# Trailing means by doubled sums on DVE, and the pooled and attention rows first in chunk 0's out-projection

## The chip, the core and the metric

One core of a Trainium2 chip runs the program. The metric is the device time of one execution in microseconds (us). TensorE is called PE here, VectorE DVE, ScalarE ACT, GpSimd POOL, and SyncE, which issues all transfers, SP.

## What is computed

One encoder layer on 2048 tokens of 1024 channels, in float32. The change touches the mixer:

```python
h = x @ w_in                                   # 1024 -> 1408: 384 value, 384 gate, 384 pool, 256 query
a = silu(layer_norm(causal_depthwise_conv(a_val * sigmoid(a_gate), width 31)))
p = pool_mixer(p_in, pool_w, pool_scale)       # 4 groups of 96 channels, windows 2, 4, 8, 16
mo = softmax attention of 4 heads from q into 256 memory tokens
y = concatenate([a, p, mo]) @ w_out            # then x = layer_norm(alpha * x + y), then a gated MLP

# pool_mixer, group g with window w:
d = win_sum / min(t + 1, w) - u                # trailing mean over w frames minus the frame
p_g = (d @ pool_w[g]) * scale
```

## The kernel before

Every float32 product is made of three fp32r matmuls (high and low parts of both operands: hi*hi, hi*lo, lo*hi; `exact_parts`). ACT makes a high part by a copy, DVE the low part by a subtraction; most names end in `_hi` and `_lo`. Two blocks follow each other, with a barrier of all engines between them.

**Projection** (`project_phase`). The tokens come in four chunks of 512. For each chunk PE makes 11 tiles of 128 outputs (tiles 0 to 5 are value and gate in turn, 6 to 8 the pool input, 9 and 10 the queries), 24 matmuls of 512 columns a tile, in `project`. ACT evacuates (`evacuate`), DVE multiplies value and gate (`gate`), SP stores the rows to DRAM by phases of eight tokens (`store_gated`, `store_rest`). Beside chunk c, DVE and PE normalise and turn the tokens of chunk c+1 (`norms`, `lows`, `turn`). Chunk 3 has no next chunk: in it DVE already builds bands and splits the first inputs of the next block (`opening.conv_band`, `opening.pair_lo`), through the tuple `Opening`.

**Mixing** (`mixing_phase`). Depthwise filters are matmuls against bands: 16 channels by 8 phases stand on the 128 partitions, and a lag of 8 tokens is a shift of one column. Channels come in pairs of groups. Conv pairs 0 to 11 take 30 matmuls of 256 columns each. Pool pairs 12 to 23 do the trailing means the same way: two matmuls of 512 columns (high and low part of the input) for each of 2, 2, 2 and 3 lags (`POOL_LAGS`), against 0/1 bands that POOL builds. POOL then corrects the first frames (`edge_link`), and SP stores the result. Between the pairs the lists of each engine (`if m == ...`) place preparation: keys and values of the memory, `fold(b)`, which multiplies the pool weights into the pooled rows of w_out for column half b, scores, softmax and attention of chunks 0 and 1 (256 tokens each), and the splitting of the w_out rows (`wout_hi`, `wout_lo`, in the order `wo_order`). Chunk 0's out-projection then runs in the order conv rows, attention rows, pooled rows; the pooled rows of chunk 0 are loaded only when all pairs are stored:

```python
store_pair(NP - 1)
for s in g_stored:
    sp.wait_ge(s, 16 * NP // 4)
load_chunk(sp, 0, 0, CT, 2 * CT, mc_loaded[0])
```

A loop over the remaining chunks follows, `chunk(c, s, before)`; its first step for PE is `scores(2, 0)` (L1067), then the out-projection of chunk 1 (L1134). Behind it lies the MLP (`ffn_phase`), which the change does not touch.

Of the kernel before, what the change touches and what calls it, by code (L numbers as in the profile page):

```python
# [11 lines left out]
P = 128  # L12
# [55 lines left out]
POOL_LAGS = (2, 2, 2, 3)  # L68
CONV_GROUPS = D_CONV // GROUP
POOL_GROUPS = D_POOL // GROUP  # L70
CONV_PAIRS = CONV_GROUPS // 2
PAIRS_ALL = CONV_PAIRS + POOL_GROUPS // 2
TAP_COLS = LAGS * PHASES
TAPS_FIRST = 5
ORDER = list(range(PAIRS_ALL))


def project_phase(nc, a, x0_d, cp_d, mix_d, used, at, banks, opening):
# [9 lines left out]
    COLS = (512, 512, 384)  # L88
    with ExitStack() as ctx:
# [15 lines left out]
        tp, wb = banks[:, 0:2, :], banks[:, 2:8, :]  # L105

        x_loaded = [sem(f"x_loaded{i}") for i in range(RING)]
# [54 lines left out]
        def _(sp):  # L162
# [31 lines left out]
            def store_rest(c):  # L194
                sp.wait_ge(evac, c * JT + 3 * CT)
                for t in range(CT):
                    sp.dma_start(phases_of(c, D_CONV + t * P), pb[:, t, :].rearrange("p (u q) -> p u q", u=TT)).then_inc(pin_stored, 16)
                if c + 1 < NCH:
                    sp.wait_ge(evac, (c + 1) * JT)
                    store_queries(sp, c)  # L200
# [19 lines left out]
            for c in range(NCH):  # L220
                if c + 1 == NCH:
# [3 lines left out]
                    opening.load_taps(sp)  # L225
                for t in range(CT):
                    if c + 1 < NCH:
                        store_x0((c + 1) * TT + t)
                    store_gated(c, t)
                    if c + 1 == NCH and t == 0:  # L230
                        sp.wait_ge(glu_stored[0], 16 * NCH)
                        for m in range(4):
                            opening.load_pair(sp, m)
                if c + 1 < NCH:
                    store_x0((c + 1) * TT + 3)
# [3 lines left out]
                store_rest(c)  # L239
            for s in glu_stored:  # L240
                sp.wait_ge(s, 16 * NCH)
            sp.wait_ge(pin_stored, 16 * NCH * CT)

        @block.gpsimd
        def _(pool):
# [4 lines left out]
            for n in range(SEQ // P):  # L250
# [4 lines left out]
                pool.tensor_tensor(s[:, 14:15], s[:, 13:14], half[:, 0:1], ALU.pow).then_inc(ln_rstd, 1)  # L255
            pool.wait_ge(x0_stored[0], 16 * len(range(0, SEQ // P, RING)))
            pool.wait_ge(tp_ready, 2 * SEQ // P)
            opening.block_mask(pool)

        @block.tensor  # L260
        def _(pe):
# [14 lines left out]
            def project(c, n):  # L276
                done = c * JT + n
                if n == 0:
                    pe.wait_ge(lo_done, 2 * TT * (c + 1))
# [47 lines left out]
            for c in range(NCH):  # L327
                for n in range(JT):
# [6 lines left out]
        def _(act):  # L335
# [12 lines left out]
            def evacuate(c, n):  # L348
                done = c * JT + n
# [33 lines left out]
            for c in range(NCH):  # L383
                for n in range(JT):
# [6 lines left out]
                    if c + 1 == NCH and n == 0:  # L391
# [7 lines left out]
        def _(dve):  # L399
# [38 lines left out]
            def gate(c, t):  # L438
                dve.wait_ge(evac, c * JT + 2 * t + 2)
# [7 lines left out]
            def norms(c, u):  # L447
                if c < NCH:
                    layer_norm(c * TT + u)
                    layer_norm_end(c * TT + u)  # L450

# [20 lines left out]
            for c in range(NCH):  # L472
# [14 lines left out]
                if c + 1 == NCH:  # L487
# [15 lines left out]
                    dve.wait_ge(proj, JT * c + 8)  # L503
# [6 lines left out]
                lows(c + 1, 0)  # L510
                norms(c + 1, 2)
                lows(c + 1, 1)
                gate(c, 1)
                norms(c + 1, 3)
                lows(c + 1, 2, 3)
                gate(c, 2)
                lows(c + 1, 4, 5, 6, 7)
# [3 lines left out]
def mixing_phase(nc, a, x0_d, cp_d, mix_d, x1_d, xop_d, h_d, wdt_d, part_d, out, used):  # L521
# [10 lines left out]
    NG = CONV_GROUPS + POOL_GROUPS  # L532
    NP = PAIRS_ALL
    LEAD = max(LAGS, max(POOL_LAGS)) - 1
    QS = SEQ // PHASES
    with ExitStack() as ctx:
# [20 lines left out]
        counts = at("pool_counts", 84992, [P, 8, PHASES])  # L557
        lead_x = at("pool_edge_x", 85248, [P, PAIRS_ALL - CONV_PAIRS, 2, 2])
        cb = at("conv_bias", 85440, [P, CONV_GROUPS])
# [2220 lines left out]
```

## Time and profile before

| | |
|---|---|
| median of 3 runs | 1909.91 us (1909.63 to 1911.79) |
| the profiled execution | 1909.76 us, its span 1908.1 us |
| projection | 0 to 272 us |
| conv pairs, pool pairs and their preparation | 273 to 378 us |
| chunk 0's out-projection | 378 to 406 us |
| loop over the other chunks | from 407 us |
| PE busy over the span | 1855.0 us (97%) |
| DVE, ACT, POOL busy | 1476.0, 947.1, 203.3 us |

The span counts from the first instruction; 1.66 us of the execution lie around it. Times of rows are microseconds from the span's start. A matmul's duration in the timeline overlaps the next one's; the distance from start to start is what it costs in a stream. All later work waits for PE to come through, so a microsecond that PE loses before the loop is one of the total, if it stays lost.

### The profile page before, as it was taken

The numbers are of one execution on the slowest core, as the hardware profiler recorded it, in microseconds if no ns is written. First come the engines' busy times: TensorE is split into PE (matmuls) and PEld (weight loads), VectorE is DVE, ScalarE is ACT, GpSimd is POOL, SyncE is SP. The second block draws the span as 40 slices with busy tenths as digits, with TensorE's granted clock in tenths as the row PEclk, the third lists the DMA queues.
The fourth block names the chain that finished last, engine by engine and source line by source line (L and its number), as shares of the span: only waits on it lengthen the run. The fifth ranks groups of instructions, "written<-read, shape, count | busy, mean of one in ns | idle before, by whom it ended". The sixth has DMA issues, their size and how long they took to land.

```text
span 1908.1 us, 26331 instructions
## 1 busy us (share of the span) xinstructions
PE 1855.0 (97%) x8754; PEld 1546.3 (81%) x8754; DVE 1476.0 (77%) x1939; ACT 947.1 (50%) x1612; POOL 203.3 (11%) x307
## 2 busy tenths in 40 slices
PE   7999999799999899999999999999999999999998
PEld 6888888688888688888888688888888787888886
DVE  6633237879998988888888987878778868667998
ACT  3111125757664655555556656565656435225231
POOL 1211022300000022121220021000000000000111
PEclk9999999999999999999999999999999999999999
DMA  6532235555445643434344342212124658647643
GB/s 232 188 110 72 72 105 164 191 162 190 146 155 201 236 144 132 143 132 143 132 143 177 134 153 102 97 70 95 71 94 155 225 210 288 219 156 274 210 172 115
DMA packets 171932, 296.14 MB, mean 155 GB/s; under 512 B 11729, under 2 KB 106193, under 8 KB 171857
## 3 DMA queue, kind: packets, MB, share of 16 engines
q1 hardware_dynamic: 171856, 295.18, 44.3%
q8 instruction: 42, 0.69, 0.1%
q14 instruction: 34, 0.27, 0.0%
HBM read 189.23 MB, written 105.91 MB: 155 GB/s over the span
## 4 chain that ended last, share of the span: by engine, by line
PE 68%; DVE 9%; ACT 3%; DMA 3%; issue 2%; SPq 1%; POOL 0%; DVEq 0%; ACTq 0%; POOLq 0%
PE banks L2262 19%; PE banks L2259 19%; PE banks L2256 19%; PE banks L1134 6%; DVE mov_lo L2476 2%; DVE sta_lo L2472 1%; PE banks L1162 1%; DVE up_and_out L2510 1%; DVE up_and_out L2507 1%; PE banks L1116 1%; DMA mov_raw<-x_operands 1%; PE banks L1067 1%; ACT mov_hi L2333 1%; DMA mix_in<-mix_scratch 1%; PE banks L1098 1%
## 5 line engine op out<-in xcount | busy, mean ns | idle before, releaser
L2256 PE MATMUL banks<-mov_hi,sta_hi 128*128 128x512 f32 x1848 | 498.0, 390 | 7.4 <-DVE up_and_out L2499 2.0
L2262 PE MATMUL banks<-mov_lo,sta_hi 128*128 128x512 f32 x1848 | 497.4, 390 | 2.9 <-DVE mov_lo L2476 2.7
L2259 PE MATMUL banks<-mov_hi,sta_lo 128*128 128x512 f32 x1848 | 496.8, 389 | 2.7 <-DVE sta_lo L2472 2.6
L2256 PEld LDWEIGHTS banks<-mov_hi,sta_hi 128*128 128x128 f32 x1848 | 345.6, 188 | 84.0 <-DVE up_and_out L2499 3.3
L2262 PEld LDWEIGHTS banks<-mov_lo,sta_hi 128*128 128x128 f32 x1848 | 346.0, 188 | 78.3 <-DVE mov_lo L2476 6.9
L2259 PEld LDWEIGHTS banks<-mov_hi,sta_lo 128*128 128x128 f32 x1848 | 346.5, 188 | 76.5 <-DVE sta_lo L2472 4.4
L2326 ACT ACTIVATE sta_hi<-sta_raw 128x512 fp32r<-128x512 f32 (+1 forms) x340 | 197.6, 611 | 130.9 <-PE banks L2262 94.9
L2472 DVE TENSOR_TENSOR sta_lo<-sta_raw,sta_hi 128x512 fp32r<-128x512 f32 (+1 forms) x340 | 223.5, 672 | 34.2 <-ACT sta_hi L2326 32.2
L2355 ACT ACTIVATE half_sums<-banks 128x512 f32<-128x512 f32 x68 | 40.7, 598 | 175.1 <-PE banks L2262 175.1
L288 PE MATMUL banks<-x0t_hi,win_hi 128*128 128x512 f32 x320 | 126.5, 395 | 0.0
L288 PE MATMUL banks<-x0t_hi,win_lo 128*128 128x512 f32 x320 | 124.8, 390 | 0.0
L288 PE MATMUL banks<-x0t_lo,win_hi 128*128 128x512 f32 x320 | 124.6, 389 | 0.0
L2510 DVE SCALAR_TENSOR_TENSOR up_and_out<-up_and_out,ffn_conv_w 128x1024 f32<-128x1024 f32 x88 | 113.1, 1285 | 11.2 <-DVE up_and_out L2507 5.3
L2503 DVE TENSOR_TENSOR up_and_out<-banks,half_sums 128x512 f32<-128x512 f32 x44 | 30.4, 691 | 115.9 <-PE banks L2262 115.9
L2403 ACT ACTIVATE up_and_out<-up_and_out,ffn_conv_b,ffn_conv_w 128x1024 f32<-128x1024 f32 x88 | 109.6, 1245 | 18.3 <-ACT up_carry L2386 7.8
L2507 DVE SCALAR_TENSOR_TENSOR up_and_out<-up_and_out,ffn_conv_w 128x1024 f32<-128x1024 f32 x88 | 112.5, 1278 | 0.0
L2346 ACT ACTIVATE half_sums<-banks 128x512 f32<-128x512 f32 x68 | 40.6, 598 | 141.1 <-PE banks L2262 136.8
L1134 PE MATMUL banks<-wout_hi,mix_hi 128*128 128x512 f32 x240 | 95.7, 399 | 1.0 <-DVE mix_lo L1648 1.0
L1134 PE MATMUL banks<-wout_hi,mix_lo 128*128 128x512 f32 x240 | 93.6, 390 | 0.0
L1134 PE MATMUL banks<-wout_lo,mix_hi 128*128 128x512 f32 x240 | 93.5, 390 | 0.0
L2472 DVE TENSOR_TENSOR sta_lo<-sta_sums,sta_hi 128x512 fp32r<-128x512 f32 (+1 forms) x136 | 90.7, 667 | 0.0
L2476 DVE TENSOR_TENSOR mov_lo<-mov_raw,mov_hi 128x2048 fp32r<-128x2048 f32 (+1 forms) x35 | 76.0, 2177 | 12.4 <-ACT mov_hi L2333 12.4
(244 smaller groups left out, 2651.2 us busy)
## 6 DMA issues: line engine op xcount, KB each, us to landing
sta_raw<-in_w_up SPq DMA_DIRECT2D x88, 512.0 KB, 4.1
hidden_scratch<-up_and_out SPq DMA_DIRECT2D x44, 512.0 KB, 2.6
y_scratch<-up_and_out SPq DMA_DIRECT2D x16, 1024.0 KB, 7.6
sta_raw<-hidden_scratch SPq DMA_DIRECT2D x32, 512.0 KB, 4.7
up_and_out<-y_scratch SPq DMA_DIRECT2D x16, 1024.0 KB, 4.8
x_operands<-x_operands_out SPq DMA_DIRECT2D x56, 256.0 KB, 4.3
mov_raw<-x_operands SPq DMA_DIRECT2D x14, 1024.0 KB, 7.6
mov_raw<-in_w_down SPq DMA_DIRECT2D x44, 256.0 KB, 4.7
```

What stands on the lines that cost most here:

```text
L288: last = pe.matmul(wb[:, done % 6, :], w, x, start=(k == 0 and i == 0), stop=(k == KT - 1 and i == 2))
L1134: last = pe.matmul(ps_y[:, b, :], w, x, start=(k == 0 and i == 0), stop=(k == KT - 1 and i == 2))
L2256: pe.matmul(psum, sa_hi[j][:, k, :], mv_hi[j][:, k, :], start=(start and k == 0), stop=False, skip_group_check=True)
L2259: pe.matmul(psum, sa_lo[j][:, k, :], mv_hi[j][:, k, :], start=False, stop=False, skip_group_check=True)
L2262: last = pe.matmul(psum, sa_hi[j][:, k, :], mv_lo[j][:, k, :], start=False, stop=(stop and k == m - 1), skip_group_check=True)
L2326: act.activation(sa_hi[j][:, 0:PAIRS[b.st], :], held(b, j), ACT.Copy).then_inc(sta_hi[j], 1)
L2355: act.activation(u[:, 1, :], ps[:, 2 + b.r, :], ACT.Copy).then_inc(u4, 1)
L2403: act.activation(cv[:, w, :], ub[:, w, 0:HT], ACT.Identity, scale=fw[:, w, bass.ds(b.i, 1), 0], bias=fb[:, w, bass.ds(b.i, 1)]).then_inc(t ...
L2472: dve.tensor_tensor(sa_lo[j][:, 0:m, :], held(b, j), sa_hi[j][:, 0:m, :].bitcast(F32), ALU.subtract).then_inc(sta_lo[j], 1)
L2476: dve.tensor_tensor(moving(mv_lo, st, j), staged(st, j), moving(mv_hi, st, j).bitcast(F32), ALU.subtract).then_inc(mov_lo_ok, 1)
L2507: dve.scalar_tensor_tensor(out=cv[:, w, :], in0=ub[:, w, P:P + HT], scalar=fw[:, w, bass.ds(b.i, 1), 1], in1=cv[:, w, :], op0=ALU.mult, op ...
L2510: dve.scalar_tensor_tensor(out=cv[:, w, :], in0=ub[:, w, EDGE:EDGE + HT], scalar=fw[:, w, bass.ds(b.i, 1), 2], in1=cv[:, w, :], op0=ALU.mu ...
```

## The change

The pool pairs, their bands and their edge corrections go. The trailing sums are made on DVE from rows of the projection: half of the tokens (`h` = 0, 1) and one window (`g` = 0 to 3) at a time, [96 channels, 8 phases, 128], with g + 1 doublings, then one operation that scales and subtracts. SP loads the rows back from DRAM and stores the result to where the pool pairs stored it. Half 0 lies in chunk 2 of the projection, half 1 in chunk 3. In chunk 3 the tiles come in the order 6, 7, 8, 0 to 5, 9, 10.

```diff
+    TILES = [list(range(JT)) for _ in range(NCH - 1)] + [[6, 7, 8, 0, 1, 2, 3, 4, 5, 9, 10]]
+            def load_pool(h, g):
+                sp.wait_ge(pooled, h * POOLED + g)
...
+                sp.dma_start(pool_u[h][:, :, :], src).then_inc(pool_in, 16)
+            def store_pooled(h, g):
+                sp.wait_ge(pooled, h * POOLED + g + 1)
...
+                sp.dma_start(dst, pool_a[h][:, :, :]).then_inc(pooled_out, 16)
...
+            def trailing_sum(src, src_halo, dst, dst_halo, s):
+                if s < PHASES:
+                    dve.tensor_tensor(dst[:, s:PHASES, :], src[:, s:PHASES, :], src[:, 0:PHASES - s, :], ALU.add)
+                dve.tensor_tensor(dst[:, 0:s, 1:QH], src[:, 0:s, 1:QH], src[:, PHASES - s:PHASES, 0:QH - 1], ALU.add)
+                if dst_halo is not None:
+                    dve.tensor_tensor(dst_halo[:, s:PHASES, :], src_halo[:, s:PHASES, :], src_halo[:, 0:PHASES - s, :], ALU.add)
+                    dve.tensor_copy(dst_halo[:, 0:s, 0:1], src_halo[:, 0:s, 0:1])
+                    dve.tensor_tensor(dst_halo[:, 0:s, 1:2], src_halo[:, 0:s, 1:2], src_halo[:, PHASES - s:PHASES, 0:1], ALU.add)
+                link(dve.tensor_tensor(dst[:, 0:s, 0:1], src[:, 0:s, 0:1], src_halo[:, PHASES - s:PHASES, 1:2], ALU.add))
+            def pool(h, g):
+                dve.wait_ge(pool_in, 16 * (n + 1))
+                if n:
+                    dve.wait_ge(pooled_out, 16 * n)
...
+                dve.scalar_tensor_tensor(out=a[:, :, :], in0=a[:, :, :], scalar=1.0 / w, in1=u[:, :, :], op0=ALU.mult, op1=ALU.subtract).then_inc(pooled, 1)
...
                     for n in range(4):
                         opening.conv_band(dve, n)
+                    pool(1, 0)
                     gate(c, 0)
+                    pool(1, 1)
                     gate(c, 1)
-                    dve.wait_ge(proj, JT * c + 4)
-                    for n in range(4, 7):
+                    pool(1, 2)
+                    dve.wait_ge(proj, place(c, 3) + 1)
+                    for n in range(4, 6):
                         opening.conv_band(dve, n)
+                    pool(1, 3)
                     opening.clear_leads(dve)
                     gate(c, 2)
+                    opening.conv_band(dve, 6)
                     for m in range(3):
                         opening.pair_lo(dve, m)
```

`place(c, n)` is tile n's place in the order. In mixing 12 pairs are left, w_out's rows come as `[5, 3, 4, 6, 7, 0, 1, 2]` instead of `[5, 3, 4, 0, 1, 2, 6, 7]`, the pooled rows of chunks 0 and 1 are loaded at pair 9, and chunk 0 goes through PE in parts. Two PSUM banks of the scores (`ps_s`) take the second 128 tokens:

```diff
                 if m == 10:
-                    fold(1)
-                if m == 11:
                     scores(1, 0)
-                if m == 12:
...
+            fold(1)
             pe.wait_ge(g_out, NG)
+            pe.wait_ge(p_l, 1)
+            project_columns(0, 0, range(CT, 2 * CT))
+            pe.wait_ge(ident_ok, 3)
+            pe.wait_ge(fold_lo, 2 * CT)
+            turn(0, 0)
+            turn(0, 1)
+            project_columns(0, 1, range(CT, 2 * CT))
+            mean(0)
+            scores(1, 1)
+            attend(0)
+            variance(0)
+            turn(1, 0)
+            pe.wait_ge(s_exp, 2 * TT)
+            project_part(1, range(CT, 2 * CT))
+            pe.wait_ge(o_lo, 1)
+            pe.wait_ge(wo_l, CT + QT)
+            project_part(0, range(2 * CT, KT))
+            turn(1, 1)
+            project_part(1, range(2 * CT, KT))
+            pe.wait_ge(c_std, 1)
+            mean(1)
+            pe.wait_ge(c_lo, 1)
+            pe.wait_ge(wo_l, KT)
+            project_part(0, range(CT))
+            variance(1)
+            project_part(1, range(CT))
+            attend(1)
+            turn_x1(0, 0)
+            pe.wait_ge(y_used, 2 * TT)
```

The lists of ACT and DVE behind pair 11 are reordered to match.

SP's list in chunk 3 of the projection, before (`val_gate` is the gated rows, `pool_in` the pool input, L791 loads conv pairs):

```order
46 L782 DMA conv_bias<-in_conv_b_rows 128x24
47 L192 DMA conv_pool_in_scratch<-val_gate 128x4x128
48 L791 DMA x_operands_out<-conv_pool_in_scratch 128x2x256 x4
49 L192 DMA conv_pool_in_scratch<-val_gate 128x4x128 x2
50 L197 DMA conv_pool_in_scratch<-pool_in 128x4x128 x3
```

and now (L226 loads rows to be pooled, L232 stores a result):

```order
54 L880 DMA conv_bias<-in_conv_b_rows 128x24
55 L214 DMA conv_pool_in_scratch<-pool_in 128x4x128 x3
56 L226 DMA pool_rows_113<-conv_pool_in_scratch 96x8x128
57 L232 DMA mix_scratch<-pool_sums_a_115 768x1x128
58 L226 DMA pool_rows_113<-conv_pool_in_scratch 96x8x128
59 L209 DMA conv_pool_in_scratch<-val_gate 128x4x128
60 L887 DMA x_operands_out<-conv_pool_in_scratch 128x2x256 x4
61 L232 DMA mix_scratch<-pool_sums_a_115 768x1x128
62 L226 DMA pool_rows_113<-conv_pool_in_scratch 96x8x128
63 L209 DMA conv_pool_in_scratch<-val_gate 128x4x128
64 L232 DMA mix_scratch<-pool_sums_a_115 768x1x128
65 L226 DMA pool_rows_113<-conv_pool_in_scratch 96x8x128
```

Each load stands behind the store of the result before it, since one buffer serves all windows of a half.

DVE's list at the end of the projection, before (L440 is a gate, L831 a low part of a conv input):

```order
126 L440 TENSOR_TENSOR val_gate<-val_gate 128x512
127 L831 TENSOR_TENSOR group_lo<-x_operands_out,wout_lo 128x2x256 x3
128 L840 TENSOR_TENSOR conv_band_94<-x_out,ln_gb 128x1280
129 L840 TENSOR_TENSOR conv_band_95<-x_out,ln_gb 128x1280
130 L840 TENSOR_TENSOR conv_band_96<-x_out,ln_gb 128x1280
131 L89 UNCONDITIONAL_BRANCH
```

and now, from the last two operations of the window of 16 on:

```order
215 L534 TENSOR_TENSOR pool_sums_a_115<-pool_sums_b_117,pool_halo_b 96x8
216 L563 SCALAR_TENSOR_TENSOR pool_sums_a_115<-pool_sums_a_115,pool_rows_113 96x1024
217 L917 MEMSET wout_lo 128x6x4
218 L917 MEMSET group_lo 128x6x4
219 L505 TENSOR_TENSOR val_gate<-val_gate 128x512
220 L932 TENSOR_TENSOR conv_band_88<-x_out,same_channel 128x1280
221 L923 TENSOR_TENSOR group_lo<-x_operands_out,wout_lo 128x2x256 x3
222 L932 TENSOR_TENSOR conv_band_89<-x_out,same_channel 128x1280
223 L932 TENSOR_TENSOR conv_band_90<-x_out,same_channel 128x1280
224 L932 TENSOR_TENSOR conv_band_91<-x_out,same_channel 128x1280
225 L93 UNCONDITIONAL_BRANCH
```

The last gate, four bands and three low parts now come behind the last pooled window, and the barrier behind them.

ACT's list at pairs 10 and 11, before (`probs` is the softmax, L1427 the high parts of a fold):

```order
119 L1395 ACTIVATE x_operands_out<-banks,conv_bias 128x256 x2
120 L814 ACTIVATE pool_hi_99<-x_operands_out 128x2x256
121 L1343 ACTIVATE probs,softmax_stats<-banks,softmax_stats 128x256 x4
122 L1327 ACTIVATE q_parts<-mix_in 64x2x256 x2
123 L1427 ACTIVATE wout_hi<-banks 128x512 x3
124 L1395 ACTIVATE x_operands_out<-banks,conv_bias 128x256 x2
```

and now:

```order
117 L1416 ACTIVATE x_operands_out<-banks,conv_bias 128x256 x2
118 L1365 ACTIVATE probs,softmax_stats<-banks,softmax_stats 128x256 x4
119 L1348 ACTIVATE q_parts<-mix_in 64x2x256 x2
120 L1357 ACTIVATE mix_hi_49<-mix_in 128x768
121 L1416 ACTIVATE x_operands_out<-banks,conv_bias 128x256 x2
122 L1438 ACTIVATE wout_hi<-banks 128x512 x3
```

The second fold has moved behind pair 11; the query parts of chunk 1 keep their place behind pair 10's softmax.

## Rows read from the trace of the kernel before

**Rows 1.** Stretches: start:end, length, busy PE, PEld, DVE, ACT, POOL, clock, DMA share, GB/s.

```profile
347.00:372.00 25.00, 20.28 (x116) 16.32 (x116) 23.86 (x52) 22.98 (x51) 12.39 (x29) 1.00 0.80 256
372.00:397.00 25.00, 20.06 (x89) 16.48 (x88) 12.00 (x16) 10.97 (x15) 3.44 (x7) 0.86 0.68 198
```

**Rows 2.** Groups of instructions by line, from 0 to 420 us.

```profile
L1172 PE MATMUL banks<-pool_hi,pool_bands 128*128 128x512 f32 x27 | 11.4, 421 | 3.1 <-issue 3.1
L1172 PE MATMUL banks<-pool_lo,pool_bands 128*128 128x512 f32 x27 | 10.6, 392 | 0.0
```

**Rows 3.** Timeline of PE, 376 to 397 us: start, duration, instruction, idle before it.

```profile
378.03 0.80 PE L1275 MATMUL banks<-wout_hi,mix_hi 128*128 128x512 f32 x1 [4.94 <-ACT x_operands_out L1398]
378.62 0.63 PE L1275 MATMUL banks<-wout_lo,mix_hi 128*128 128x512 f32 x1
379.05 0.63 PE L1275 MATMUL banks<-wout_hi,mix_hi 128*128 128x512 f32 x1
384.93 0.39 PE L1143 MATMUL banks<-wout_lo,mix_hi 128*128 128x512 f32 x1
385.16 0.39 PE L1143 MATMUL banks<-wout_hi,mix_lo 128*128 128x512 f32 x1
```

**Rows 4.** The chain that ended last, 205 to 410 us: start, duration, what.

```profile
292.14 6.02 PE banks L1181 x48
310.67 7.51 PE banks L1190 x48
```

**Rows 5.** Timeline of ACT, 212 to 242 us.

```profile
228.48 0.60 ACT L356 ACTIVATE val_gate<-banks 128x512 f32<-128x512 f32 x1 [4.84 <-PE banks L288]
```

**Rows 6.** DMA issues of three stretches: KB each, median us from issue to landing.

```profile
conv_pool_in_scratch<-pool_in SPq DMA_DIRECT2D x9, 256.0 KB, 2.9
...
mix_in<-mix_scratch SPq DMA_DIRECT2D x10, 512.0 KB, 4.9
...
x_out<-in_w_out SPq DMA_DIRECT2D x5, 512.0 KB, 5.0
```

**Rows 7.** Timeline of DVE: full-width and short operations.

```profile
347.06 0.17 DVE L829 COPY pool_edge_x<-x_operands_out 128x4 f32<-128x4 f32 x1 [1.41 <-ACT pool_hi L814]
356.64 0.41 DVE L1596 TENSOR_TENSOR conv_sum<-mix_in 128x256 f32<-128x256 f32 x1
357.09 0.42 DVE L1597 TENSOR_TENSOR conv_sum<-conv_sum,mix_in 128x256 f32<-128x256 f32 x1
402.48 1.22 DVE L1670 TENSOR_TENSOR x_out<-x_out,ln_gb 128x1024 f32<-128x1024 f32 x1
...
L425 DVE SCALAR_TENSOR_TENSOR x<-x,ln_stats,ln_gb 128x1024 f32<-128x1024 f32 x16 | 20.5, 1284 | 7.2 <-POOL ln_stats L255 7.0
```

**Rows 8.** Timeline of DVE around the end of the projection.

```profile
246.04 1.89 DVE L831 TENSOR_TENSOR group_lo<-x_operands_out,wout_lo 128x512 fp32r<-128x512 f32 x3
255.69 4.29 DVE L840 TENSOR_TENSOR conv_band<-x_out,ln_gb 128x1280 fp32r<-128x1280 f32 x3 [7.75 <-PE banks L288]
272.93 0.06 DVE L1691 MEMSET eps<- 128x1 f32 x1 [12.95 <-PEq L89]
```

**Rows 9.** Timeline of ACT, then of DVE, behind conv pair 10.

```profile
337.27 0.84 ACT L1395 ACTIVATE x_operands_out<-banks,conv_bias 128x256 f32<-128x256 f32 x2 [3.00 <-PE banks L1162]
338.52 0.48 ACT L1343 ACTIVATE probs<-banks,softmax_stats 128x256 f32<-128x256 f32 x1
340.32 1.28 ACT L1327 ACTIVATE q_parts<-mix_in 64x512 fp32r<-64x512 f32 x2
...
342.35 1.39 DVE L1588 TENSOR_TENSOR q_parts<-mix_in,q_parts 64x512 fp32r<-64x512 f32 x2
```

**Rows 10.** Timelines of DVE and ACT behind conv pair 11.

```profile
372.70 0.96 DVE L1634 TENSOR_TENSOR mix_in<-mix_in,conv_rstd 128x768 f32<-128x768 f32 x1
...
376.65 0.84 ACT L1363 ACTIVATE mix_hi<-conv_sq 128x768 fp32r<-128x768 f32 x1
```

**Rows 11.** Timeline of PE: the first residual products of the loop.

```profile
408.26 0.58 PE L1134 MATMUL banks<-wout_hi,mix_hi 128*128 128x512 f32 x1
```

More of the change, by code:

```diff
@@ L255, in _ @@
                 pool.tensor_tensor(s[:, 14:15], s[:, 13:14], half[:, 0:1], ALU.pow).then_inc(ln_rstd, 1)
+                if n == 7:
+                    pool.memset(no_halo[:, :, :], 0.0).then_inc(starts_ok, 1)
+                    pool.memset(starts[:, :, :, :], 1.0).then_inc(starts_ok, 1)
+                    pool.wait_ge(starts_ok, 2)
+                    for g, w in enumerate(POOL_WINDOWS):
+                        for t in range(w - 1):
+                            r, q = t % PHASES, t // PHASES
+                            last = pool.memset(starts[:, g, r, q:q + 1], w / (t + 1))
+                    last.then_inc(starts_ok, 1)
             pool.wait_ge(x0_stored[0], 16 * len(range(0, SEQ // P, RING)))
             pool.wait_ge(tp_ready, 2 * SEQ // P)
+            pool.wait_ge(pooled, POOLED)
             opening.block_mask(pool)
@@ L276, in project @@
             def project(c, n):
-                done = c * JT + n
-                if n == 0:
+                done = place(c, n)
+                if done == c * JT:
                     pe.wait_ge(lo_done, 2 * TT * (c + 1))
@@ L327, in _ @@
             for c in range(NCH):
-                for n in range(JT):
+                for n in TILES[c]:
                     if c or n >= 4:
@@ L348, in evacuate @@
             def evacuate(c, n):
-                done = c * JT + n
+                done = place(c, n)
                 act.wait_ge(proj, done + 1)
@@ L383, in _ @@
             for c in range(NCH):
-                for n in range(JT):
+                for n in TILES[c]:
                     evacuate(c, n)
@@ L510, in _ @@
                 lows(c + 1, 0)
+                if c == 2:
+                    pool(0, 0)
                 norms(c + 1, 2)
@@ L513, in _ @@
                 gate(c, 1)
+                if c == 2:
+                    pool(0, 1)
                 norms(c + 1, 3)
@@ new lines, in project_columns @@
+            def project_columns(u, b, ks):
+                bank, tok, cols = (ps_s if u else ps_y)[:, b, :], slice(u * P, (u + 1) * P), slice(b * 512, (b + 1) * 512)
+                for k in ks:
+                    for i, (w, x) in enumerate(exact_parts(mx_hi[0][:, k, tok], mx_lo[0][:, k, tok], wo_hi[:, k, cols], wo_lo[:, k, cols])):
+                        last = pe.matmul(bank, w, x, start=(k == CT and i == 0), stop=(k == CT - 1 and i == 2))
+                if CT - 1 in ks:
+                    last.then_inc(y_ready, 1)
@@ L1170, in pair @@
+                for g in range(2):
+                    n = 2 * m + g
+                    pe.wait_ge(gt_ok, n + 1)
+                    bank, tap = bank_of(m)[:, g * QS:(g + 1) * QS], gt[band_place(n)][:, :].rearrange("p (e s j) -> p e s j", e=2, j=P)
+                    for s in range(LAGS):
                         cols = slice(LEAD - s, LEAD - s + QS)
-                        for i, x in enumerate((h, l)):
-                            last = pe.matmul(bank, band_h[:, first + s, :], x[:, :, cols], start=(s == 0 and i == 0), stop=(s == lags - 1 and i == 1))
@@ L1173, in pair @@
-                    last.then_inc(g_mm, 2)
+                        for i, (w, x) in enumerate(exact_parts(tap[:, 0, s, :], tap[:, 1, s, :], h[:, g, cols], l[:, g, cols])):
+                            last = pe.matmul(bank, w, x, start=(s == 0 and i == 0), stop=(s == LAGS - 1 and i == 2))
+                    last.then_inc(g_mm, 1)
             def keys():
@@ L1522, in _ @@
             deviation(1)
+            norm(0, 0)
             query_hi(2, 0)
-            norm(0, 0)
+            attn_hi(1, 1)
             swish(1, 1)
```

477 lines of the change are left out of this document (183 added, 294 removed).

## The prediction

> **What bounds the kernel now.** I read the views in this order: the busy shares, the stretches, PE's timeline from 272 to 409 us, then the lists of DVE, ACT and SP there. PE is busy 97% of the span, and the projection and the loop give it no pause, so only two places can move: the end of the projection, and the stretch from the conv pairs to the loop. In 347 to 397 us PE is busy 40.3 of 50 us, while DVE and ACT are nearly full in the first half (23.9 and 23.0 of 25 us) and half empty in the second [rows 1]. The largest pause is 4.94 us behind the last pool pair, and the matmuls after it start 0.43 us apart where the usual distance is 0.23 [rows 3]: the granted clock mean of that stretch is 0.86 [rows 1], between the levels of 1.2 and 2.4 GHz. In the projection DVE had 12.95 us to spare before the barrier [rows 8].
>
> **PE work that goes.** The pool pairs are 27 + 27 matmuls of 512 columns [rows 2]; at 0.23 us from start to start [rows 3] they are 12.3 us. Behind them go the pauses at 350, 363, 366 and 373 us: the last is 4.94, all of them 9.6, and the slow clock after the last costs 2.6 (twelve matmuls at 0.43 instead of 0.23). The transposes and scores between the pool pairs stay, but lose the pairs as cover.
>
> **Chunk 2 of the projection.** Half 0 adds some 20 us to DVE, which is busy 15 of that chunk's 60 us. Walking its list, the latest low part that the next turn needs is ready 1.5 us before PE asks, and the last one at 203 us, where PE wants it at 212. I cost this half at nothing; its cover is that idle DVE. If it were gone, PE would wait at a turn, a microsecond or two.
>
> **Chunk 3 of the projection.** This is the first term. The third tile of a chunk is evacuated at 228.48 + 0.60 = 229.1 [rows 5]. Three stores take 1.5 us to issue and the last lands about 2.5 later, the median being 2.9 [rows 6]: 233.1. Now a chain begins in which nothing overlaps: load, DVE sums, store and next load, DVE sums, four times over.
> - Sums. A full-width add of 1024 elements takes 1.22 us and a scaled subtraction 1.28; a dependent add starts 0.04 us after the end of the one before, an independent one about 0.08 before it, and a tiny one takes 0.16 [rows 7]. A doubling is two adds with together 1024 elements (1.2) and a tiny linked one (0.2), and 0.23 more where the halo is doubled too. So the four windows cost 2.7, 4.3, 5.9 and 7.5: 20.4 us.
> - Transfers. The first load is 384 KB alone, 3.5 us. The others come 0.5 us behind a store of the same size. 512-KB loads in the same 512-byte pieces, issued two at a time, take 4.9 us [rows 6]; here three quarters of that data move, so I take 4.5 and a round trip of 5.0. The bounds are 3.5 (a store alone lands in 2.9) and 6.5.
> - Tail. Behind the last window stand a gate 0.6, a band 1.4, three low parts 1.9 and three bands 4.3 [rows 8]: 8.2 with the memsets.
>
> The sum is 233.1 + 3.5 + 20.4 + 3 x 5.0 + 8.2 = 280.2. The barrier now opens at 272.9 [rows 8], since PE and ACT end there. It will open **7.3 us later**. PE will have stood for over 7 us and restart at the slow clock. What that costs is 2.6 us after 4.94 idle [rows 3], and 1.5 in the only other place where the clock fell (48 matmuls in 7.51 against 6.02, [rows 4]); I take 2.1 here and below. One microsecond of it is hidden, as PE now waits 0.99 for the low part of w_mk after the first four pairs. First term: 7.3 + 1.1 = **+8.4**.
>
> The Trainium skill, page "DMA: Bandwidth & Descriptors", section "Anatomy of one DMA — SWDGE (gpsimd) path", fits a transfer as about 2.0 us and its bytes at 436 GB/s, 2.9 us for 384 KB; its figures are for transfers issued from GpSimd, and no row here is that fast at this size with a neighbour in flight. By that estimate three round trips would be 10 instead of 15, and the total 5 us less. The page "VectorE: DVE Perf Modes", section "The TRN2 errata", says that each operation pays a fixed extra, so that many small ones are dear; it would charge all 51 instructions of this half in full, 22.9 instead of 20.4 (an estimate). The trace agrees on durations, but shows independent ones overlapping.
>
> **Pair 10 to the loop.** I walk this in the old clock, leaving the +8.4 out.
> - Pair 10 ends at 337.2. Now `scores(1, 0)` comes next and needs the query parts of chunk 1, which stand on ACT behind pair 10's evacuation and its softmax [rows 9]. With the split of pool pair 13 gone, the softmax starts at 338.0, the query copy ends at 341.1, DVE's part at 342.7. Before, the second fold (5 us) and pair 11 covered this. **PE stands 5.5 us** and pays 2.1 for the clock.
> - Scores 1.0, pair 11 3.6, fold 4.8: 354.3. The pooled part for the first 512 outputs covers the fold's evacuation but for 0.4. `turn(0, 1)` stands 1.2 for the low parts of `turn(0, 0)`. Pooled part, mean, scores, attention, variance, turn follow with small waits: 367.2.
> - PE then has 4.1 + 2.7 + 0.9 + 2.7 us of pooled and attention rows and a turn: 377.7. The conv rows need `c_lo` and all eight rows of w_out. On DVE, busy from 358 on, the scaling ends at 375.0. Swish takes 3.8 from there (373.66 to 377.49, [rows 10]), but `conv_lo` stands behind the last w_out row, whose load waits for row 5's low part (376.3), lands 4.4 later (5.0 median, [rows 6]), and is split by 383.4; `conv_lo` ends at 384.3. **PE stands 6.7 us** and pays 2.1 again.
> - Conv rows for two token tiles 8.2 and attention 2.9 end at 397.7. The loop opens on residual, norm and chunk 2's query parts on DVE at 400.7, and chunk 1's out-projection needs `pooled_lo` at 404.1. It starts at 408.26 now [rows 11].
>
> Second term: **-4.1**. The 24.5 us that go come back as 22 us in the places above. DVE stands to PE at the loop's start as before, so I expect nothing to be won or lost later. What the POOL bands did to DVE (0.3 us at most) I leave out.
>
> **Sum.** 1909.76 + 8.4 - 4.1 = **1914.1 us**, against the profiled execution's own time, 0.15 below the median of the runs. About 0.2%, 3.8 us, is what a measurement of this kernel can tell from no change: 1906.1 to 1913.7.
>
> **The rivals.**
> 1. *Short round trips.* The chain in chunk 3 runs at 3.5 us a trip, or the sums overlap more: the barrier opens 4 to 5 us earlier, the clock costs the same, and the total is 1909.5. For it: the store alone lands in 2.9. Against it: each load follows a store in the same queue.
> 2. *The out-projection closes up*, the rival on the faster side. Its place is the conv rows of chunk 0. If the last w_out row and `conv_lo` are there when PE has done the attention rows at 377.7, the pause of 6.7 and its 2.1 of slow clock do not occur: 1914.1 - 8.8 = 1905.3. It decides from 5 us on: with DVE 5 us ahead of my walk PE stands under 2. For it: DVE is half empty in the stretch from 372 [rows 1], and eight pool splits have left it. Against it: the load of the last row depends on DVE's own list.
> 3. *A longer chain.* Round trips of 6.5 add 4.5 and dearer sums 2.5: 1921. For it: the conv loads and gated stores share the queues between the trips.
> 4. *The change does not do what it says*: half 0 is not hidden and PE waits in chunk 2. I see 1.5 us of room at the nearest turn, so 1916 to 1917.
>
> **How the numbers follow.** The forecast as worked out has half the chance, with 1910.5 to 1918.5 as its own range. Rival 1 has 0.17, rival 2 0.13, rivals 3 and 4 together 0.20. The range 1906.5 to 1921.0 takes in rivals 1 and 4, the short end of 3, and leaves out most of rival 2. Of the forecast's half, 0.2 lies below 1913.7. So faster 0.13, same 0.17 + 0.20 = 0.37, slower 0.30 + 0.20 = 0.50.
>
> **What would show it.** In the changed profile: DVE's last band before the barrier ends near 280 us and PE's first band matmul stands near 280.5, with a pause of some 8 us and a slow clock behind it; four loads of pool rows, each over 4 us, with sums of 2.7, 4.3, 5.9 and 7.5 us between them; no new pause of PE from 152 to 212 us; a pause of 5 to 6 us before the scores behind pair 10; one of 6 to 7 before the conv rows of chunk 0, ended by a low part on DVE; PE's work from there to the loop without others above 2.5 us. The prediction is wrong if the barrier opens within 2 us of 272.9, if PE finds the query parts ready, or if the loop brings back or loses more than 2 us.

## The result, and the profile after

The changed kernel takes **1919.4 us** (median of 5 runs, 1918.18 to 1920.69), the kernel before 1909.63 (5 runs, 1908.73 to 1911.79): ratio 1.0052, 95% interval 1.0041 to 1.0064. Forecast was 1914.1. The direction was right and the loss, 9.8 us, is more than twice the 4.3 of the forecast. The profiled execution of the changed kernel spans 1917.6 us against 1908.1, so the 9.5 us can be followed in the two traces.

**The end of the projection.** DVE in chunk 3, timeline of the changed kernel (start, duration, instruction, idle time before it and what ended it):

```profile
236.82 1.09 DVE L528 TENSOR_TENSOR pool_sums_a<-pool_rows 96x896 f32<-96x896 f32 x1 [11.33 <-DMA pool_rows<-conv_pool_in_scratch]
...
245.09 1.09 DVE L528 TENSOR_TENSOR pool_sums_b<-pool_rows 96x896 f32<-96x896 f32 x1 [4.69 <-DMA pool_rows<-conv_pool_in_scratch]
...
255.14 1.09 DVE L528 TENSOR_TENSOR pool_sums_a<-pool_rows 96x896 f32<-96x896 f32 x1 [3.86 <-DMA pool_rows<-conv_pool_in_scratch]
...
266.24 1.09 DVE L528 TENSOR_TENSOR pool_sums_b<-pool_rows 96x896 f32<-96x896 f32 x1 [2.44 <-DMA pool_rows<-conv_pool_in_scratch]
...
272.41 1.22 DVE L563 SCALAR_TENSOR_TENSOR pool_sums_a<-pool_sums_a,pool_rows 96x1024 f32<-96x1024 f32 x1
...
277.40 4.28 DVE L932 TENSOR_TENSOR conv_band<-x_out,same_channel 128x1280 fp32r<-128x1280 f32 x3
282.04 0.06 DVE L1682 MEMSET eps<- 128x1 f32 x1 [0.35 <-PEq L93]
```

and SP's queue beside it:

```profile
228.82 1.51 SPq L214 DMA_DIRECT2D conv_pool_in_scratch<-pool_in  x3
233.01 0.57 SPq L226 DMA_DIRECT2D pool_rows<-conv_pool_in_scratch  x1
239.46 0.59 SPq L232 DMA_DIRECT2D mix_scratch<-pool_sums_a  x1
240.09 0.65 SPq L226 DMA_DIRECT2D pool_rows<-conv_pool_in_scratch  x1
```

The chain is there as drawn: the four windows' sums take 2.6, 4.2, 5.8 and 7.4 us, and before each the DVE waits for its rows. From the end of a window's sums to the start of the next it is 5.7, 5.8 and 5.3 us, 16.8 in all. The barrier opens at 282.04 instead of 272.93 [rows 8].

**From the barrier to the loop.** Timeline of PE, the starts behind a pause:

```profile
282.16 0.55 PE L1206 MATMUL banks<-wout_lo,conv_band 128*128 128x256 f32 x1 [10.48 <-PEq L93]
...
303.03 0.39 PE L1215 MATMUL banks<-mix_hi,mix_hi 128*128 128x256 f32 x1 [0.48 <-DVE mix_lo L1675]
...
352.13 0.58 PE L1110 MATMUL banks<-keysT_hi,q_parts 128*128 128x256 f32 x1 [5.62 <-DVE q_parts L1588]
...
392.07 0.80 PE L1190 MATMUL banks<-wout_hi,mix_hi 128*128 128x512 f32 x1 [4.32 <-DVE mix_lo L1638]
...
412.49 0.49 PE L1177 MATMUL banks<-wout_hi,mix_hi 128*128 128x512 f32 x1 [2.26 <-DVE mix_lo L1605]
```

The kernel before starts there with

```profile
273.06 0.36 PE L1162 MATMUL banks<-wout_lo,conv_band 128*128 128x256 f32 x1 [1.09 <-PEq L89]
```

PE left its last projection matmul at 282.16 - 10.48 = 271.7, against 273.06 - 1.09 = 272.0 before, so half 0 in chunk 2 cost nothing. The first of the five rows answers to 273.06 before, the second to 292.14 [rows 4], the last to 408.26 [rows 11]: later by 9.1, 10.9 and **4.2 us**. The pause of 4.94 [rows 3] is gone, and in its place are two stands (pauses in which PE waits) of 5.62 and 4.32. A matmul of 256 columns that lasts 0.55 or 0.58 instead of 0.36 to 0.39, and one of 512 with 0.80 instead of about 0.5, mark the slow clock behind the long stands.

**Behind the loop.** Nothing was forecast here. The last long product of the loop, behind a pause, stands at 595.38 before and 600.11 now, +4.7. Then comes the opening of the MLP, where its first operands are loaded and split. PE's timeline before:

```profile
595.38 0.50 PE L1134 MATMUL banks<-wout_hi,mix_hi 128*128 128x512 f32 x1 [1.02 <-DVE mix_lo L1648]
...
645.55 1.20 PE L2262 MATMUL banks<-mov_lo,sta_hi 128*128 128x512 f32 x4 [1.31 <-DVE mov_lo L2476]
...
647.54 1.20 PE L2256 MATMUL banks<-mov_hi,sta_hi 128*128 128x512 f32 x4 [0.79 <-ACT sta_hi L2326]
```

and after:

```profile
600.11 0.50 PE L1177 MATMUL banks<-wout_hi,mix_hi 128*128 128x512 f32 x1 [1.02 <-DVE mix_lo L1648]
...
651.37 1.20 PE L2234 MATMUL banks<-mov_lo,sta_hi 128*128 128x512 f32 x4 [1.94 <-DVE mov_lo L2448]
653.36 2.08 PE L2228 MATMUL banks<-mov_hi,sta_hi 128*128 128x512 f32 x4 [0.79 <-ACT sta_hi L2298]
```

The stand for `mov_lo` grew from 1.31 to 1.94 us, and the four matmuls that follow take 2.08 instead of 1.20. The stretches (start:end, length, PE busy, granted clock, DMA share, GB/s) say the same, before and then after:

```profile
640.00:665.00 25.00, 22.36 (x95) 1.00 0.43 161
```

```profile
645.00:670.00 25.00, 22.27 (x85) 0.86 0.44 163
```

A mean of 0.86 between the levels of 2.4 and 1.2 GHz is 7 of the 25 us at the lower one. Behind the opening the kernel is 6.9 to 7.1 us late. Two more losses stand in the chain that ended last, at the change from the up- to the down-projection. Before:

```profile
1566.41 7.95 DMA y_scratch<-up_and_out
1574.80 7.18 DMA mov_raw<-in_w_down
```

After:

```profile
1573.50 9.25 DMA y_scratch<-up_and_out
1583.18 7.23 DMA mov_raw<-in_w_down
...
1610.69 8.87 DMA mov_raw<-wdown_sums_scratch
```

At 1573.50 the kernel is 7.1 us late, behind that store 8.4, and at the end 9.5. So of the 9.5 us the forecast's stretch explains 4.2, the first products of the loop at the slow clock 0.5, the MLP's opening 2.4, the store 1.3 and a load that lands later 1.1. PE runs at the slow clock behind the store too, and is 10.0 us late at 1598; within 10 us it has that back, since the kernel before stands there and the changed one does not.

### The profile page after: what moved, and what is told of

The parts are those of the page before. It is cut to its first block, busy times and chain, and to the rows that moved or that the text cites. A ratio compares the mean times of both kernels' runs of the same rounds, so it can differ in the third digit from the quotient of the medians.

```text
span 1917.6 us, 26149 instructions
## 1 busy us (share of the span) xinstructions
PE 1849.6 (96%) x8700; PEld 1543.2 (80%) x8700; DVE 1504.5 (78%) x1998; ACT 934.4 (49%) x1584; POOL 175.4 (9%) x250
## 4 chain that ended last, share of the span: by engine, by line
PE 70%; DVE 9%; DMA 3%; ACT 2%; issue 2%; POOL 0%; SPq 0%; DVEq 0%; ACTq 0%; POOLq 0%
PE banks L2234 19%; PE banks L2228 19%; PE banks L2231 19%; PE banks L1177 7%; DVE mov_lo L2448 2%; PE banks L1206 1%; DMA mov_raw<-x_operands 1%; DVE sta_lo L2444 1%; PE banks L1159 1%; PE banks L1110 1%; DVE up_and_out L2482 1%; PE banks L1190 1%; DVE up_and_out L2479 1%; ACT mov_hi L2305 1%; PE banks L1130 1%
## 5 line engine op out<-in xcount | busy, mean ns | idle before, releaser
L1177 PE MATMUL banks<-wout_hi,mix_hi 128*128 128x512 f32 x224 | 89.9, 401 | 3.3 <-DVE mix_lo L1605 2.3
L1177 PE MATMUL banks<-wout_hi,mix_lo 128*128 128x512 f32 x224 | 88.1, 393 | 0.0
L1177 PE MATMUL banks<-wout_lo,mix_hi 128*128 128x512 f32 x224 | 87.9, 392 | 0.0
```

Source lines behind the costliest of these rows:

```text
L1177: last = pe.matmul(ps_y[:, b, :], w, x, start=(k == 0 and i == 0), stop=(k == KT - 1 and i == 2))
```

## The experiments

Two questions: are the two terms of the forecast what they were taken for, and where do the 4.8 us behind the loop come from? All ratios are to the kernel before on the same chip, with their 95% intervals; 0.001 is 1.9 us.

| kernel | ratio | interval | clock of the profiled run |
|---|---|---|---|
| the change | 1.0052 | 1.0041 to 1.0064 | 0.988 |
| e1 no chain of half 1 | 0.9993 | 0.9984 to 1.0002 | 0.994 |
| e2 tail ahead | 1.0024 | 1.0013 to 1.0034 | 0.989 |
| e3 load before store | 1.0053 | 1.0040 to 1.0067 | 0.989 |
| e4 fold at pair 10 | 1.0014 | 1.0005 to 1.0023 | 0.993 |
| e5 change, 131 waits more | 1.0038 | 1.0025 to 1.0052 | 0.989 |
| e6 before, 125 waits more | 1.0009 | 1.0000 to 1.0018 | 0.996 |
| e7 = e2 + e4 | 0.9988 | 0.9979 to 0.9997 | 0.992 |
| e8 = e7, attend(1) ahead | 0.9979 | 0.9969 to 0.9989 | 0.994 |
| e9 = e8 + 131 waits | 0.9969 | 0.9957 to 0.9980 | 0.995 |
| e10 = e1 + e4 | 0.9953 | 0.9940 to 0.9967 | 0.995 |
| e11 before, 250 waits more | 1.0044 | 1.0030 to 1.0058 | 0.996 |

### e1: without the chain of half 1

```diff
-                    load_pool(1, 0)
-                    store_pooled(1, 0)
-                    load_pool(1, 1)
+                    for g in range(POOLED):
+                        store_pooled(1, g)
...
-                    pool(1, 0)
                     gate(c, 0)
-                    pool(1, 1)
```

(and so for the other windows; the stores take half 0's last buffer, so the pooled rows of half 1 are left out.)

> Leaves out the pooling of half 1: no loads and no sums in chunk 3 of the projection, and four stores of half 0's last window stand where the results went, so the pooled rows of half 1 are not what the reference wants. It measures the first term by itself. Theory A (the chain of sums and round trips sets the barrier, the tail of gate and bands behind it): the DVE's first instruction behind the barrier returns from 282.0 us to 272.9 plus at most 1, and PE's clock falls less there, so keys start at 292 to 293 instead of 303.0. Theory B (the barrier waits for another thing that the change brought, a store or a query DMA): it stays above 276. Of the time: A alone gives 1919.4 - 9.1 - 1.5 = about 1909. If the further 4.5 us that lie behind 440 us in the changed kernel (1477.5 us from the attend of unit 3 to the end, against 1473.0 before) belong to the loop as the change leaves it, they stay, and the time is 1909; if they are a matter of where the clock and the DMAs happen to fall, they may go, and it is 1904.5.

Timeline of PE in e1:

```profile
272.99 0.36 PE L1196 MATMUL banks<-wout_lo,conv_band 128*128 128x256 f32 x1 [1.09 <-PEq L93]
...
291.83 0.39 PE L1205 MATMUL banks<-mix_hi,mix_hi 128*128 128x256 f32 x1 [0.74 <-DVE mix_lo L1665]
```

Theory A holds: PE starts behind the barrier at 273.0 and on the keys at 291.8 instead of 303.0. The run gains 0.0059, **11.3 us**, for a term that the forecast had at 8.4. The opening of the MLP kept its stand of 1.96 us.

### e2: the tail ahead of the last window

```diff
                     pool(1, 1)
                     gate(c, 1)
+                    dve.wait_ge(proj, place(c, 3) + 1)
+                    for n in range(4, 6):
+                        opening.conv_band(dve, n)
                     pool(1, 2)
...
+                    for n in range(7, 9):
+                        opening.conv_band(dve, n)
                     pool(1, 3)
```

(Gate 2, the leads and the three low parts move ahead of the last window too; bands 9 and 6 stay behind it.)

> The same work, with bands 4 and 5, gate 2, the leads, the three low parts and bands 7 and 8 moved into the waits for the DMA; only bands 9 and 6 are left behind the last window. Theory A: the last window's sums start when their rows land or the DVE is free, some 267 instead of 266.2, end at 274.3, and two bands (2.9 us) follow: barrier at 277.2 instead of 282.0, so -4.8 at the keys, 1914.6 if all of it reaches the end. Rival: the chain is stretched by what is put into its waits (the rows of window 3 wait for bands), barrier at 279 or later, less than 3 us won.

DVE, then SP's queue, in e2:

```profile
278.69 0.06 DVE L1683 MEMSET eps<- 128x1 f32 x1 [1.32 <-PEq L93]
```

```profile
274.59 0.58 SPq L232 DMA_DIRECT2D mix_scratch<-pool_sums_a  x1
278.62 0.92 SPq L163 DMA_DIRECT2D mix_scratch<-q_out  x2
```

The run gains 0.0028, 5.3 us, as expected, though the barrier opens at 278.7 and not at 277.2. DVE is done 1.3 us earlier: now the last window's store, issued at 274.59, is what the block ends with.

### e3: the load before the store

```diff
-                    store_pooled(1, 0)
-                    load_pool(1, 1)
+                    load_pool(1, 1)
+                    store_pooled(1, 0)
```

> In chunk 3 the load of the next window's rows is issued ahead of the store of the finished one, for all three trips. Theory A1 (the round trip of 5.6 us is 0.63 us of the store's issue on SP plus 5.0 from the load's issue to the rows): each trip 0.6 shorter, barrier at 280.1, -1.9, time 1917.5. A2 (store and load share the DMA engines, and the load suffers from it): each trip 1.5 to 2 shorter, barrier at 276 to 277.5, time 1914 or so. A3: the store is late instead, and the next sums wait for it (their wait names the stores too): no gain, 1919.4.

DVE in e3, second window:

```profile
244.67 1.09 DVE L528 TENSOR_TENSOR pool_sums_b<-pool_rows 96x896 f32<-96x896 f32 x1 [4.35 <-DMA mix_scratch<-pool_sums_a]
```

Theory A3, nearly in full. The wait is now ended by the store and not by the rows; the barrier opens 0.7 us earlier and the time is the same (1.0053). A trip is bound by two transfers at once, and either order of a trip ends within half a microsecond of the other as long as the sums wait for both.

### e4: the fold back at pair 10

```diff
                 if m == 10:
-                    scores(1, 0)
+                    fold(1)
-            fold(1)
+            scores(1, 0)
```

(with `fold_out(1)` and `fold_low(1)` moved likewise on ACT and DVE.)

> The second half of the fold goes back behind pair 10, scores(1,0) behind pair 11. Theory C (the 5.6 us in which PE stands for the query's low part exist only since the fold no longer covers them, and the slow clock behind costs 1.8): scores(1,0) start at once, and the out-projection's first matmuls come 7 us earlier than 373 or so; what of it reaches the end hangs on the next wait: conv rows wait for DVE's low parts (4.3 us idle), which did not move as much. If DVE bounds there, 1 to 2 us are won: 1917 to 1918.5. If all is PE's: 1912.4. Rival D (the stand returns elsewhere in full, since DVE and ACT have the same work between): 1919.4.

Timeline of PE in e4: the starts behind a pause from pair 10 on.

```profile
360.26 0.94 PE L1130 MATMUL banks<-ident,probs 128*128 128x128 f32 x6 [1.07 <-DVE probT_lo L1644]
...
385.20 0.57 PE L1190 MATMUL banks<-wout_hi,mix_hi 128*128 128x512 f32 x1 [4.61 <-DVE mix_lo L1638]
```

All of it was PE's: the stand of 5.62 and its slow clock are gone, and the conv rows start 6.9 us earlier with the same stand before them (4.61 against 4.32). The run gains 0.0038, **7.3 us**. The caution in the expectation, that DVE would bound at the conv rows, was wrong: the low part from DVE that ends the stand there came 6.9 us earlier too.

### e7 and e10: do the two places add up?

> The edits of e2 and e4 together. If their places are independent, -5.2 and -7.3 from 1.0052 of the kernel before: ratio 0.9987, 1905.9 against 1908.4. If both give back the same slow clock (the fold's gain contains a spell that a shorter barrier already spared), the sum is short by 2: 1908.

> e1 and e4 together: neither the chain of half 1 nor PE's stand for the query's low part, so what is left of the change is what it takes away from PE in the mixing phase, less what is lost at the MLP's opening. The pooled rows of half 1 are wrong again (four stores of half 0's last window in their place). If the two places are independent: 0.9993 - 0.0038 = 0.9955, 1899.6. If they share a slow spell: up to 2 us more.

They add: 0.9988 against 0.9986 from the parts, 0.9953 against 0.9955. So within the intervals the two costs are independent, and e10 says what the change would be worth without both: 9.0 us faster than before.

### e8: attention ahead of the conv rows

```diff
             mean(1)
+            attend(1)
             pe.wait_ge(c_lo, 1)
...
             project_part(1, range(CT))
-            attend(1)
```

(On top of e7, and with `conv_lo(0, 0)` ahead of `turned_lo(1, 1)` on DVE.)

> e7, with attend(1) ahead of PE's wait for the conv rows' low parts (where it stands 4.2 to 4.6 us) and conv_lo(0,0) ahead of turned_lo(1,1) and wout_lo(7) on DVE. Theory H: attend(1) (24 matmuls, 3.0 us) can start when its probabilities' low parts are there, 1.3 us or more after PE comes free, so 2 to 3 us of the stand are filled with work that lay behind it, and the stand falls to 1 to 2 us; the slow spell behind it may go as well: 2 to 4 us less than e7. Rival: what follows (the layer norm's sums, the loop's first scores) is bound by DVE's chain and not by PE: less than 1 us.

Timeline of PE in e8:

```profile
377.83 0.39 PE L1160 MATMUL banks<-probT_hi,values_hi 128*128 128x256 f32 x1 [2.33 <-DVE probT_lo L1645]
...
393.03 1.09 PE L1142 MATMUL banks<-ident,x_out 128*128 128x128 f32 x8 [3.38 <-DVE x_out L1672]
...
398.49 0.79 PE L1178 MATMUL banks<-wout_hi,mix_hi 128*128 128x512 f32 x1 [0.45 <-DVE mix_lo L1606]
```

The stand falls from 4.62 in e7 to 2.33, but 2.8 us come back before the transposes of chunk 0's result, where DVE's residual and norm are late (3.38 instead of 0.54). The loop's first product starts at 398.49 instead of 401.94, and 1.7 us of it reach the end, with intervals of e7 and e8 that overlap: a little under what was expected, between the theories.

### e5, e6, e9, e11: the losses behind the loop

In e1 to e4 the opening of the MLP had the same long stand (1.94 to 1.97 us) and a fall of the clock behind it, whatever the kernel did before. One more thing differs between the traces there: the queue named instruction, which brings 16 KB at a time. These edits change nothing but the number of PE's instructions, and with it the moments of those packets (131 waits more in e5 and e9, 125 in e6, 250 in e11):

```diff
-            pe.wait_ge(ident_ok, 2)
+            for _ in range(132):
+                pe.wait_ge(ident_ok, 2)
```

> The changed kernel with 131 further waits on a semaphore that has long been raised, on PE, ahead of its first transpose (PE idles there until 10.6 us, so they should cost nothing by themselves). They move all later PE instructions by 131 places, and with them the moments at which the DMA queue called instruction brings PE's next 16 KB. In the changed kernel such a packet (0.94 us on one of the 16 DMA engines) lies at 609.5 us, in the middle of the loads of the MLP's first operands, and another of 8 KB at 625.9; in the kernel before, one alone, at 620.4. Theory F (the rows of mov_raw land 0.7 to 0.9 us late at the MLP's opening because of where those packets fall, PE stands 1.94 instead of 1.31 us there, and the slow clock follows): with PE's packet moved to some 593 the stand falls back towards 1.3 us and the slow spell behind it is absent in most runs: 1919.4 - 2 to 4 = 1915.5 to 1917.5. Rival G (the stand comes from the changed order of the loop's transfers, or from the state in which the loop ends, and the packets are no part of it): same stand of 1.9 us, same spell, 1919.4 within 1.

> The other way round: the kernel before with 125 such waits, which bring PE's packet of 16 KB from 620.4 to where the changed kernel has it, counted from the last chunk's out-projection (604.8). Theory F: the stand at the MLP's opening grows from 1.31 to 1.9 us and a slow spell follows in most runs: 1911 to 1913 against 1908.4. Rival G: 1908.4 within 0.7, granted clock of the run 0.996 to 0.997 as before.

> e8 with the 131 waits of e5. Theory F: the stand at the MLP's opening falls from 1.96 to about 1.3 us, and the run gains what e5 gained over the changed kernel, 1.4 thousandths: ratio 0.9979 - 0.0014 = 0.9965, 1901.5 against 1908.2. Rival: e5's gain was another (a slow spell of 6.8 us that became one of 3.4; e8 shows no spell at the opening at all in its profile), then 0.6 us at most: 0.9976.

> The kernel before with 250 further waits at PE's start instead of e6's 125, which had brought the packet of PE's instructions only to 612.6 us (stand 1.35 us, and no spell). Theory F: with 250 it falls near 606, among the first loads of mov_raw, and the stand grows towards 1.9 us, with a slow spell behind it in some runs: 1911 to 1913. If the packet lands beside the loads, the stand stays 1.3 and the time that of e6, 1909 to 1910. Rival G: stand 1.3 though the packet lies where the changed kernel has it.

The stand in e5, in e9 and in e11 (timeline of PE, with the row behind it for e11):

```profile
650.71 1.20 PE L2235 MATMUL banks<-mov_lo,sta_hi 128*128 128x512 f32 x4 [1.31 <-DVE mov_lo L2449]
```

```profile
637.40 1.20 PE L2236 MATMUL banks<-mov_lo,sta_hi 128*128 128x512 f32 x4 [1.31 <-DVE mov_lo L2450]
```

```profile
651.14 1.20 PE L2263 MATMUL banks<-mov_lo,sta_hi 128*128 128x512 f32 x4 [1.94 <-DVE mov_lo L2477]
653.12 2.07 PE L2257 MATMUL banks<-mov_hi,sta_hi 128*128 128x512 f32 x4 [0.79 <-ACT sta_hi L2327]
```

With nothing changed but the number of PE's instructions, the changed kernel gets the short stand (e5, 1.0038 instead of 1.0052, -2.7 us), the kernel before gets the long one and the slow matmuls behind it (e11), and the best version gains 1.9 us (e9). The intervals of e5 and the change, and of e9 and e8, overlap a little, but the stands in the traces do not (1.94 and 1.96 against 1.31). Rival G has fallen for the stand.

The gains are not the opening's alone. In the traces e5 comes to the MLP 0.5 us later than the change, wins 2.1 us on it at the opening and 2.1 from there to the end, most of it at the change of stages. e9 comes to the MLP 1.7 us later than e8, wins 1.0 at the opening and 2.9 behind it. So e9's time came out as forecast (0.9969 against 0.9965) for another reason than the one given: e8 had no slow clock at the opening to lose. The slow clock is not tied to the long stand either: e5 still has some of it behind its short one (a granted clock of 0.93 over 645 to 670 us).

The times given in these expectations for the packets were read on a clock some 11 us late, so the packet that matters is not the one named there; that 131 waits moved the right one away as well is luck. The view of the DMAs over 630 to 636 us of the changed kernel, with the queue's packet in it and the landing of the two loads of 1 MB that are issued there:

```profile
q8 instruction: 1, 0.02, 0.9%
issues: line engine op xcount, KB each, median us to landing
mov_raw<-x_operands SPq DMA_DIRECT2D x2, 1024.0 KB, 9.4
```

From 631 to 637 us of e5, the same place in its program, there is none, and the landing is

```profile
mov_raw<-x_operands SPq DMA_DIRECT2D x2, 1024.0 KB, 8.6
```

and in e11, from 630 to 636 us:

```profile
q8 instruction: 1, 0.02, 1.0%
issues: line engine op xcount, KB each, median us to landing
mov_raw<-x_operands SPq DMA_DIRECT2D x2, 1024.0 KB, 10.1
```

Counted from the product that starts at 595.38 before, a packet falls 30 to 32 us later in the change and in e1, e2, e3, e4, e7, e8, e10 and e11, just as those loads go out, and all nine stand 1.94 us or more. In the kernel before, e5, e6 and e9 the packets fall at 8 to 17 us and again at 46 to 52, and these four stand 1.31 to 1.35. The whole MLP divides alike: from its first product to its last these four take 1280.2 to 1281.7 us (before 1280.8, e5 1281.5), the other nine 1282.6 to 1285.6 (the change 1285.6). e6 was no test of the theory, since its 125 waits put no packet at the time of those loads. Of e6's +0.0009 this explains nothing; its profile shows only a longer stand at 1584 us (1.24 instead of 0.48).

e11 costs 8.4 us in all, of which 4 are the waits themselves: PE's first transpose is issued at

```profile
15.16 3.65 PE L273 MATMUL banks<-ident,x 128*128 128x128 f32 x16 [15.16 <-issue]
```

instead of 10.95. By the end of the loop it is only 2.9 late (598.26 against 595.38), mostly because the clock stayed low for less time behind its stand before the conv rows; at the opening it is 5.6 late, at the end 7.4.

The store at the change of the MLP's stages behaves alike. In e5 it stands in the chain that ended last as

```profile
1572.38 7.87 DMA y_scratch<-up_and_out
```

instead of 9.25 us, and PE's stand behind it is, in the change and then in e5,

```profile
1593.39 0.97 PE L2228 MATMUL banks<-mov_hi,sta_hi 128*128 128x512 f32 x3 [1.82 <-ACT half_sums L2318]
```

```profile
1590.82 0.97 PE L2229 MATMUL banks<-mov_hi,sta_hi 128*128 128x512 f32 x3 [0.36 <-ACT half_sums L2319]
```

In nine of the thirteen traces a packet falls within 5 us behind the store's issue, and it lands in 8.3 to 9.3 us; in the other four (before, e5, e6, e9) it lands in 7.1 to 8.0. The waits alone switch it both ways: 9.25 to 7.87 us in e5, 9.28 to 7.09 in e9, 7.95 to 9.19 in e11. The packet is not all that makes PE stand there, for e6 stands 1.24 us with a store of 7.34.

## Why the prediction was right in sign and short in size

**Removed PE work, half 0 in chunk 2.** As worked out. PE leaves the projection at the same time, and the pool pairs and their pauses are gone.

**The chain in chunk 3.** The mechanism and the sums held. Two parts of the term were mis-sized. *A round trip of 5.0* was 5.6 in the mean: the load was taken as 4.5 us and took 5.0 (240.09 to 245.09), 5.2 and 4.6, and it is issued 0.66 us behind the end of the sums, not 0.5. That is 1.8 us over three trips; with a first load of 3.8 instead of 3.5, a tail 0.2 longer, sums 0.3 shorter and a start 0.1 earlier it puts the barrier at +9.1 instead of +7.3. *The clock's restart*, 2.1 with 1.0 hidden, was 2.3 with 0.5 hidden. The term is +10.9 at the keys and 11.3 by e1, not +8.4. Another 1.5 came back at once: the fall of the clock that the values met before (7.51 us, [rows 4]) did not occur, and pair 10 ends 9.3 us late. That is luck: behind the same stand of 1.8 us it did occur in e2 and e3 (a granted clock of 0.83 over 10 us, against 1.00 in the change).

The Trainium skill's page "DMA: Bandwidth & Descriptors", "Anatomy of one DMA — SWDGE (gpsimd) path", would by the prediction's estimate have given trips of 3.4 us and a total 5 us lower; the measured 5.6, and 3.8 for the first load alone instead of 2.9, decide against using it for transfers of this queue. Of the Trainium skill's page "VectorE: DVE Perf Modes", section "The TRN2 errata", the fixed extra shows in the tiny operations (0.15 us for one element a partition), but the estimate that charges every one in full does not hold: the four windows took 20.1 us, not 22.9.

**Pair 10 to the loop.** The stands were forecast at 5.5, 1.2 and 6.7 us and measured 5.62, 1.07 and 4.32; the loop's first out-projection starts 4.2 us late where 8.4 - 4.1 = 4.3 was forecast. That agreement is partly luck: the first term was 0.9 larger at pair 10 and the second gained 5.1 instead of 4.1, since the low part that ends the stand before the conv rows came 1.6 us sooner than walked, counted from pair 10. The sentence that the 24.5 us "come back as 22 us" does not fit its own term: 24.5 - 22 is 2.5 and not 4.1, and the stands and slow clocks named there add up to 18. The -4.1 hangs on the walk's end alone, 404.1 against 408.26.

**"I expect nothing to be won or lost later."** This is the step that failed, and it carries the whole miss, 5.3 us in the traces: 0.5 in the first products of the loop and 4.8 in the MLP, 2.4 at its opening and 2.4 at the change of stages. What is shown is that most of the 4.8 hangs on the number of PE's instructions: with 131 waits more (e5) the MLP takes 1281.5 us instead of 1285.6, against 1280.8 before. By the ratios, whose intervals overlap a little, it is 2.7 us. Any edit that changes the number of PE's instructions moves the packets among the loads and stores. That the packets themselves are the cause is argued, since the two go together in thirteen traces and moving instructions alone switches both; how a packet on one DMA engine delays a landing by 0.8 us or more was not shown. The 0.5 in the loop and the late load at the change of stages (1.1) were read in the trace and not taken apart.

**The rivals.** Short trips (1) and a closed-up out-projection (2) did not occur; the longer chain (3) did in part, with trips of 5.6 between 5.0 and its 6.5; half 0 (4) was hidden.

## What to carry to other kernels

Work moved to an idle engine is free only where its chain of transfers fits too: here 20 us of sums were hidden in one place and cost 11 us in the other, for want of 9 us in front of a barrier. Look for what the moved code used to cover: the fold that stood between the softmax and the scores was worth 7.3 us and nothing but its place had to change. A difference of 0.1 to 0.2% far behind an edit can come from the number of instructions alone (e5, e9), so a kernel that is judged at that level should be tried with a few more of them; e9, the change with the fold put back, the tail and the attention ahead and 131 empty waits, is 0.3% faster than the kernel before (1901.7 us, ratio 0.9969).

## What the hardware showed

- A packet of 16 KB of PE's instructions among saturated loads goes with landings of 9.4 to 10.1 us instead of 8.6 to 8.8 (the median of two 1-MB loads), and the stand that follows is longer by 0.6 us.
- A stand that grew from 1.31 to 1.94 us was followed by the slow clock in 8 of the 9 traces that had it (not in e8), and in the four with 1.31 to 1.35 us only e5 showed it. In the change it made the matmuls behind it another 2.3 us later (5.8 us late at 651.37, 8.1 at 670), of which 1.3 came back at a pause that only the kernel before has.
- 131 waits on a raised semaphore on PE before its first matmul cost nothing (it starts at 10.59 us in e5 and at 10.62 in the change), 250 cost 4.2 us.
